# A two-layer trunk on one core: the adaLN products become steps of the first lap, and the expert steps are dealt anew

## The chip, the cores and the metric

The kernel runs on one core of a Trainium2 chip. The metric is the device time of one execution in microseconds. A change of less than 0.5% (about 20 us here) can't be told from none.

## The reference, cut to what matters

A trunk of two layers over 512 tokens of width 1024. Each layer has a token mixer (GLA, sparse attention and RWKV-7 side by side, merged by gates) and an expert mixer (PEER). Both are modulated by one conditioning vector `c`:

```python
cond = jax.nn.silu(c)                                   # (1, 1024)
for l in range(2):
    mod = cond @ w_ada[l] + b_ada[l]                    # (1024) x (1024, 6144): 25.2 MB of weights a layer
    sh_m, sc_m, gt_m, sh_f, sc_f, gt_f = jnp.split(mod, 6, axis=-1)
    h = _rms(x, g_norm_mix[l]) * (1.0 + sc_m) + sh_m
    ...                                                 # three branches from one projection of h
    x = x + gt_m * (merged @ w_out[l])
    h2 = _rms(x, g_norm_ffn[l]) * (1.0 + sc_f) + sh_f
    x = x + gt_f * _peer(h2, w_q, sub_keys, u, v)       # 8 heads x 16 experts a token: u and v rows gathered
return _rms(x, g_final)
```

Nothing of `mod` depends on `x`: both layers' products can be made at any time after `c` is there.

## The kernel before

**Laps.** The 512 tokens are two halves of 256. A lap is one layer's trunk (norm, three branches, merge, output projection, second norm, routing) for one half: laps 0 and 1 are the halves of layer 0, laps 2 and 3 those of layer 1. The routing names 256 sets of 128 expert rows; set by set, POOL gathers 128 rows of 8 KB (1.05 MB) into one of six row buffers `row` (L1941), DVE forms the dot products (L1526), ACT the gate (L1094 to L1098), and PE sums the weighted rows (L617). I call this one expert step. The experts of lap n run beside the trunk of lap n + 1, and those of lap 3 alone at the end, which I call the tail.

**Order.** Everything in an engine's queue is in program order. Where expert steps stand in it is set by the tables `STEPS`, one string per lap and engine: the trunk's code calls `turns.place()` at each of its waits and bank openings, and the next digit of the string says how many steps are issued there. `turns.rest()` at a lap's end issues what is left, so a lap's 256 expert steps are always done before the next lap starts. The routing of half of the previous lap's sets is itself inside the expert steps (`PIECES`: sets 0 to 10, 16 to 37 and 40 to 61 carry pieces of it on DVE); the RWKV part of a lap may start only after the last piece.

**Weights.** SP brings the trunk's weights through three buffers `weights` in the order of `lap_blocks` (L67), each of about 1 MB, each waiting until PE has used the one three before.

**adaLN.** `conditioning(g, ...)` (PE at L678 to L695, ACT at L1141, DVE `modulation` at L1570) makes 512 of the 6144 outputs. Two 1 MB blocks of `w_ada` come through the `weights` ring, PE multiplies them in 4 strips (L686, 8 instructions a group of two blocks), ACT copies the bank (L1144), and PE turns the row into four columns (L693). In laps 0 and 2 twelve groups stand in the trunk's order: four before the first norm can be applied, two after the first projection, and six among the RWKV projections. In laps 1 and 3 there is none.

**Lap sections.** For the tables below a lap is cut at DVE's first instruction of: RWKV's core (L1697), its output (L1755), the merge (L1867), the attention's logits (L1892), the output projection's sum (L1912) and the next lap. I call the sections A to F.

## Time and profile before

| | |
|---|---|
| median of 3 runs | 4129.56 us (4129.32 to 4144.49) |
| span of the profiled execution | 4126.0 us, 3.6 us less than the median |
| first gather of laps 0, 1, 2, 3's experts | 672.4, 1561.6, 2528.6, 3421.6 us |
| so lap 0 | 672.4 us |
| lap 1, lap 2, lap 3 | 889.2, 967.0, 893.0 us |
| tail | 704.4 us |
| busy | PE 76%, DVE 60%, ACT 39%, POOL 27% of the span |
| moved | 1315.65 MB, of it 1073.8 by gathers |

The profiled execution's own time is that of its span and what lies around it; the page gives only the span, so the difference of 3.6 us to the median is carried along. The lap times are distances between first gathers: a gather waits for the routing of its half, which is the last thing a lap's trunk does.

### The profile page before, as it was taken

What the parts mean: (1) busy time and instruction counts of PE and PEld (TensorE: products, weight loads), DVE (VectorE), ACT (ScalarE), POOL (GpSimd) and SP (SyncE); (2) the same over time, 40 slices, a digit from 0 to 9 for tenths busy, and PEclk for the clock granted to TensorE, in tenths of its full rate; (3) what the DMA queues carried; (4) which work ended last, traced back from release to release, by engine and by line L of the source; (5) the groups of instructions that cost most, each with busy time, mean ns of one, the idle gap of its engine ahead of it and who ended that gap; (6) DMA issues with size and microseconds to landing.
All of it is one profiled execution on the core that took longest, in us unless ns stands there. A gap on an engine that the chain in (4) does not pass through costs nothing.

```text
span 4126.0 us, 64511 instructions
## 1 busy us (share of the span) xinstructions
PE 3133.2 (76%) x22584; PEld 1950.6 (47%) x22584; DVE 2479.2 (60%) x6208; ACT 1629.4 (39%) x4703; POOL 1110.2 (27%) x1028
## 2 busy tenths in 40 slices
PE   7788988658989886758989887658989884445444
PEld 4576776325556563425556555325556561111111
DVE  2332317987468557677555548987468548955544
ACT  2214124534553534334463434434553533333333
POOL 0000001234233312224332321334333312443332
PEclk8769998769989996859889997769989995555555
DMA  7302435889989978989899996889989976999997
GB/s 257 115 1 89 125 118 220 324 345 377 371 354 417 388 294 335 355 314 377 344 360 386 370 396 230 339 338 375 370 345 419 387 294 252 400 405 421 421 419 310
DMA packets 247588, 1315.65 MB, mean 319 GB/s; under 512 B 21216, under 2 KB 35168, under 8 KB 116192
## 3 DMA queue, kind: packets, MB, share of 16 engines
q0 software_dynamic: 147456, 1073.81, 65.0%
q1 hardware_dynamic: 99808, 237.72, 16.0%
q8 instruction: 180, 2.95, 0.3%
q14 instruction: 144, 1.18, 0.1%
HBM read 1309.34 MB, written 2.10 MB: 318 GB/s over the span
## 4 chain that ended last, share of the span: by engine, by line
PE 31%; DMA 21%; DVE 19%; issue 8%; ACT 8%; PEld 8%; DVEq 2%; ACTq 1%; PEldq 1%; POOL 1%; POOLq 0%; SPq 0%
DMA row<-uv,e_idx 14%; DVE row L1526 6%; PE bank L617 6%; PE bank L671 6%; PE bank L657 5%; PEld bank L657 3%; DMA weights<-w_in 3%; DMA weights<-w_ada 2%; PE bank L1002 2%; PE bank L934 2%; PEld bank L671 2%; PEld bank L934 2%; DVE reg L1424 1%; DVE reg L1419 1%; ACT e_diag L1098 1%
## 5 line engine op out<-in xcount | busy, mean ns | idle before, releaser
L1941 POOL DMA_INDIRECT row<-uv,e_idx x1024 | 1110.0, 1084 | 2978.7 <-PE bank L617 2078.9
L1526 DVE CUSTOM_DVE_ANT_0 row<-row,e_rep 128x1024 f32<-128x1024 f32 x1024 | 1239.4, 1224 | 721.9 <-DMA row<-uv,e_idx 672.3
L617 PE MATMUL bank<-row,e_diag 128*32 128x256 f32 x8192 | 824.5, 491 | 646.2 <-ACT e_diag L1098 608.2
L617 PEld LDWEIGHTS bank<-row,e_diag 128*32 128x32 f32 x8192 | 195.2, 123 | 1154.5 <-ACT e_diag L1098 910.8
L1094 ACT ACTIVATE e_ge<-e_dot 128x1 f32<-128x1 f32 x1024 | 206.2, 201 | 1176.6 <-DVE e_dot L1526 1158.5
L671 PE MATMUL bank<-hT,weights 128*128 128x256 f32 (+2 forms) x2176 | 533.3, 400 | 34.6 <-DMA weights<-w_in 19.5
L671 PEld LDWEIGHTS bank<-hT,weights 128*128 128x128 f32 (+2 forms) x2176 | 409.4, 193 | 159.1 <-issue 53.6
L657 PE MATMUL bank<-hT,weights 128*128 128x256 f32 x1536 | 366.6, 387 | 13.8 <-issue 12.8
L1098 ACT ACTIVATE e_diag<-mask,e_wg 128x32 f32<-128x32 f32 x1024 | 329.1, 321 | 75.4 <-issue 5.6
L1096 ACT ACTIVATE e_wg<-e_gate,e_ge 128x1 f32<-128x1 f32 x1024 | 301.5, 294 | 73.3 <-issue 3.1
L657 PEld LDWEIGHTS bank<-hT,weights 128*128 128x128 f32 x1536 | 280.7, 190 | 101.3 <-issue 66.1
L934 PE MATMUL bank<-reg,weights 128*128 128x256 f32 x768 | 186.8, 386 | 0.0
L934 PEld LDWEIGHTS bank<-reg,weights 128*128 128x128 f32 x768 | 141.7, 190 | 38.1 <-issue 21.0
L1867 DVE SCALAR_TENSOR_TENSOR reg<-reg,bank 128x256 f32<-128x256 f32 x96 | 40.3, 420 | 186.1 <-PEq L936 183.1
L1419 DVE MAX8 reg<-reg 128x8 f32<-128x128 f32 (+1 forms) x384 | 97.5, 322 | 61.3 <-ACTq L1368 57.9
L1002 PE MATMUL bank<-reg,weights 128*128 128x256 f32 x512 | 118.0, 387 | 3.0 <-issue 1.8
L1328 ACT ACTIVATE reg<-bank 128x256 f32<-128x256 f32 x96 | 36.7, 382 | 211.4 <-PE bank L657 211.0
L1424 DVE FIND_INDEX8 reg<-reg 128x8 uint32<-128x128 f32 (+1 forms) x384 | 118.7, 329 | 0.0
L1130 ACT ACTIVATE reg<-bank 128x256 f32<-128x256 f32 (+3 forms) x128 | 49.6, 388 | 173.5 <-PE bank L671 116.9
L686 PE MATMUL bank<-weights,condb 128*32 128x512 f32 x384 | 64.2, 767 | 59.3 <-DMA weights<-w_ada 56.4
L786 PEld LDWEIGHTS bank<-reg 64*64 64x64 f32 x2560 | 91.8, 148 | 35.3 <-ACTq L1244 18.2
L786 PE MATMUL bank<-reg 64*64 64x64 f32 x2560 | 105.1, 237 | 4.2 <-ACTq L1244 3.8
(270 smaller groups left out, 3836.8 us busy)
## 6 DMA issues: line engine op xcount, KB each, us to landing
weights<-w_ada SPq DMA_DIRECT2D x48, 1024.0 KB, 8.1
weights<-w_mac SPq DMA_DIRECT2D x64, 768.0 KB, 8.4
weights<-w_in SPq DMA_DIRECT2D x44, 1024.0 KB, 8.3
weights<-w_mb SPq DMA_DIRECT2D x32, 768.0 KB, 8.6
weights<-w_out SPq DMA_DIRECT2D x16, 1024.0 KB, 14.1
weights<-w_pq SPq DMA_DIRECT2D x16, 1024.0 KB, 6.2
row<-uv,e_idx POOLq DMA_INDIRECT x1024, 9.8
weights<-w_in SPq DMA_DIRECT2D x8, 1056.0 KB, 5.9
```

The lines of the kernel that those rows point to most:

```text
L617: last = mm(acc_ps[g % 2][c * QT:(c + 1) * QT, 0:2 * P], e_diag[:, n % RING, :], row[n % RING][:, D + c * 2 * P:D + (c + 1) * 2 * P], star ...
L657: last = mm(ps[:, 0:n], a, b, start=(i == 0), stop=(i == len(parts) - 1))
L671: last = mm(ps[p0:p0 + m, 0:SH], w[:, k, j:j + m], hT[:, 4 * kh + k, :], start=(kh == 0 and k == 0), stop=(kh == 1 and k == 3))
L786: last = mm(ps[b, i * 64:(i + 1) * 64], a_[b, x, :], b_[b, x, :], start=True, stop=True)
L934: last = mm(ps[:, 0:SH], w[:, 8 + k, :], y[:, k, :], start=(k == 0), stop=(k == 3))
L1002: last = mm(ps[:, 0:SH], w[:, k, j * P:(j + 1) * P], m_o[:, 4 * kh + k, :], start=(kh == 0 and k == 0), stop=(kh == 1 and k == 3))
L1094: A(e_ge[:, r:r + 1], e_dot[:, r:r + 1], ACT.Gelu)
L1096: A(e_wg[:, r:r + 1], e_gate[:, j:j + 1], ACT.Copy, scale=e_ge[:, r:r + 1])
L1098: A(e_diag[:, r, :], mask, ACT.Copy, scale=e_wg[:, r:r + 1]).then_inc(diag_ready, 1)
L1424: V.max_index(places[:, g, 8 * r:8 * r + 8], vals[:, g, 8 * r:8 * r + 8], src[:, g, :])
L1526: V.tensor_tensor_reduce(row[r][:, 0:D], row[r][:, 0:D], e_rep[g % 2], 1.0, 0.0, ALU.mult, ALU.add, e_dot[:, r:r + 1]).then_inc(dots, 1)
L1941: pool.indirect_dma_start(row[r], None, uv, bass.IndirectOffsetOnAxis(ap=e_idx[:, j:j + 1], axis=0)).then_inc(rows_landed[r], 16)
```

## The change

In the new kernel no adaLN block goes through the `weights` ring. POOL issues all 48 blocks of both layers (L1940 of the new file) into the six `row` buffers, which hold nothing until the first gather, each after PE has used the block six before. Groups 0 to 3 of layer 0 stay where they are in lap 0. The other 20 groups, 8 of layer 0 and all 12 of layer 1, are "steps" of lap 0, placed by a fourth string per engine. They use the two banks that the expert steps will use, and each waits until ACT has copied the one before. DVE adds the bias once per layer.

```diff
-    o = ada(0, 1, 2, 3) + [("rw3",)] + ada(4, 5) + two("rw1") + ada(6) + [("wa",)] + ada(7) + two("rw0") + ada(8) + two("rw2") + ada(9, 10, 11)
+    o = [("rw3",)] + two("rw1") + [("wa",)] + two("rw0") + two("rw2")
...
+        a_sum = [e_rep[0][:, 0:512], e_rep[0][:, 512:1024]]
+        condb = v3(e_rep[1][:, 0:KD * 32], KD)
...
+            def ada_strips(ps, n, done):
+                for kh in range(2):
+                    b = 2 * n + kh
+                    w = v3(row[b % RING], 4)
+                    pe.wait_ge(ada_landed[b % RING], 16 * (b // RING + 1))
+                    for k in range(4):
+                        last = mm(ps[32 * k:32 * k + 32, :], condb[:, 4 * kh + k, :], w[:, k, :], start=(kh == 0), stop=(kh == 1))
+                    last.then_inc(ada_used[b % RING], 1)
+                pe.drain().then_inc(done, 1)
...
+            def ada_steps():
+                for n in range(ADA_FIRST, L * ADA + 1):
+                    pe.wait_ge(ad_copied, n)
+                    if n < L * ADA:
+                        ada_strips(acc_ps[0], n, ad_filled)
+                        yield True
+                    if n > ADA_FIRST:
+                        if n - 1 == ADA:
+                            pe.wait_ge(mod_taken, 1)
+                        ada_columns(acc_ps[1][:, 4 * n - 4:4 * n], n - 1).then_inc(mod_filled, 1)
+                        yield True
...
-                turns = Turns(expert_steps(lap - 1), STEPS["PE"][lap - 1]) if lap else Turns()
+                turns = Turns(expert_steps(lap - 1) if lap else ada_steps(), STEPS["PE"][lap])
...
+            for b in range(2 * L * ADA):
+                l, g, kh = b // (2 * ADA), b // 2 % ADA, b % 2
+                if b >= RING:
+                    pool.wait_ge(ada_used[b % RING], b // RING)
+                pool.dma_start(v3(row[b % RING], 4), w_ada[l].rearrange("(k p) n -> p k n", p=P)[:, 4 * kh:4 * kh + 4, 512 * g:512 * (g + 1)])\
+                    .then_inc(ada_landed[b % RING], 16)
...
-        "1000000010020100020010010010010020001111101111110000220390000000r00001000002100000210000020000000000002001001100000000"
+        "1002327410011021001040000100001402101010410611000000021cb000001021001100000110000001000001000010000100100000040000000"
```

The last pair is the start of PE's string for lap 1. The strings of laps 1 and 2 are new on all engines. Those of lap 3 read almost as before. The number of expert steps that DVE's order has in each section, counted from the order of both programs:

| section | lap 1 before | lap 1 now | lap 2 before | lap 2 now |
|---|---|---|---|---|
| A, start to RWKV core | 61 | 73 | 61 | 76 |
| B, RWKV core | 54 | 64 | 58 | 66 |
| C, to the merge | 47 | 66 | 48 | 63 |
| D, to the logits | 35 | 23 | 27 | 24 |
| E, to the output sum | 43 | 30 | 36 | 27 |
| F, to the next lap | 16 | 0 | 26 | 0 |

In lap 3 no section's start stands more than 6 steps from where it was.

**Place 1: PE in lap 0, from the last RWKV projection to the RWKV core (L749, now L742).** Before, the last three adaLN groups, two blocks (L686) and a turn into columns (L693) each, stand between; the rows tell in which `weights` buffer each block lies:

```order
L686 MATMUL bank4<-weights2,condb 32x512 x4
L686 MATMUL bank4<-weights0,condb 32x512 x4
L693 MATMUL bank5<-sc,reg 128x1 x4
L686 MATMUL bank0<-weights1,condb 32x512 x4
L686 MATMUL bank0<-weights2,condb 32x512 x4
L693 MATMUL bank1<-sc,reg 128x1 x4
L686 MATMUL bank2<-weights0,condb 32x512 x4
L686 MATMUL bank2<-weights1,condb 32x512 x4
L693 MATMUL bank3<-sc,reg 128x1 x4
L693 MATMUL bank4<-sc,reg 128x1 x4
L657 MATMUL bank5<-reg,con 128x256
L657 MATMUL bank0<-reg,con 128x256
```

Now the last two groups ahead of the core, and the first behind its first instructions (L618 are the strips, L624 the columns, L673 the trunk's L657 of before); the blocks lie in the `row` buffers:

```order
L673 MATMUL bank2<-reg,con 128x256
L618 MATMUL bank6<-row2,e_rep1 32x512 x4
L618 MATMUL bank6<-row3,e_rep1 32x512 x4
L624 MATMUL bank7<-sc,e_rep0 128x1 x4
L618 MATMUL bank6<-row4,e_rep1 32x512 x4
L618 MATMUL bank6<-row5,e_rep1 32x512 x4
L624 MATMUL bank7<-sc,e_rep0 128x1 x4
L742 MATMUL bank3<-reg 128x256 x2
L742 MATMUL bank4<-reg 128x256 x2
L618 MATMUL bank6<-row0,e_rep1 32x512 x4
L618 MATMUL bank6<-row1,e_rep1 32x512 x4
L624 MATMUL bank7<-sc,e_rep0 128x1 x4
```

Of the 24 groups, 21 stand ahead of the core's first instruction (before: 12) and 3 within its first stage, the last behind the first L769 (the old L776).

**Place 2: PE at the start of lap 2, from the first norm's sum (L657, now L673).** Before, adaLN groups (L686, L693) alternate with expert steps (L617; L578 prepares the next unit's rows):

```order
L657 MATMUL bank<-hT,con 128x256 x8
L686 MATMUL bank<-weights,condb 32x512 x12
L617 MATMUL bank<-row,e_diag 32x256 x12
L686 MATMUL bank<-weights,condb 32x512 x4
L693 MATMUL bank<-sc,reg 128x1 x4
L617 MATMUL bank<-row,e_diag 32x256 x4
L686 MATMUL bank<-weights,condb 32x512 x4
L617 MATMUL bank<-row,e_diag 32x256 x8
```

Now the first projection (L712, the old L711) follows the norm at once, with expert steps (L606) between:

```order
L673 MATMUL bank<-hT,con 128x256 x8
L712 MATMUL bank<-hT,weights 128x256 x8
L606 MATMUL bank<-row,e_diag 32x256 x4
L712 MATMUL bank<-hT,weights 128x256 x8
L606 MATMUL bank<-row,e_diag 32x256 x8
L687 MATMUL bank<-hT,weights 128x256 x12
```

All adaLN rows are gone from lap 2.

**Place 3: PE in lap 1, from the output projection (L1002, now L995) to the second expert projection (L671, now L687).** Before, expert steps (L617) stand all through it:

```order
L1002 MATMUL bank<-reg,weights 128x256 x32
L617 MATMUL bank<-row,e_diag 32x256 x4
L1002 MATMUL bank<-reg,weights 128x256 x8
L617 MATMUL bank<-row,e_diag 32x256 x4
L1002 MATMUL bank<-reg,weights 128x256 x12
L617 MATMUL bank<-row,e_diag 32x256 x4
L1002 MATMUL bank<-reg,weights 128x256 x12
```

Now there is trunk work alone until the lap's end (L980 sums squares, L1014 scores, L1022 turns rows):

```order
L995 MATMUL bank<-reg,weights 128x256 x64
L980 MATMUL bank<-hT,con 128x256 x8
L687 MATMUL bank<-hT,weights 128x256 x32
L1014 MATMUL bank<-weights,reg 128x128 x8
L1022 MATMUL bank<-con,hT 128x128 x8
L687 MATMUL bank<-hT,weights 128x256 x32
```

The lap's expert steps have all moved ahead of the output projection; lap 2 reads the same.

## Rows read from the trace of the kernel before

**Rows 1.** The page, part 2: forty slices of the span, in tenths or GB/s.
```profile
DMA  7302435889989978989899996889989976999997
GB/s 257 115 1 89 125 118 220 324 345 377 371 354 417 388 294 335 355 314 377 344 360 386 370 396 230 339 338 375 370 345 419 387 294 252 400 405 421 421 419 310
```

**Rows 2.** The page, part 4: the chain that ended last, by engine.
```profile
PE 31%; DMA 21%; DVE 19%; issue 8%; ACT 8%; PEld 8%; DVEq 2%; ACTq 1%; PEldq 1%; POOL 1%; POOLq 0%; SPq 0%
```

**Rows 3.** Windows of laps 1 to 3: stretch, length, busy (count) per engine, PEclk, DMA share, GB/s.
```profile
672.40:890.00 217.60, 136.18 (x814) 72.07 (x814) 200.79 (x621) 104.22 (x275) 73.35 (x67) 0.71 0.89 348
890.00:1048.90 158.90, 132.28 (x1869) 88.00 (x1870) 114.31 (x222) 65.08 (x220) 59.53 (x53) 0.91 0.90 354
1048.90:1210.10 161.20, 143.45 (x840) 86.24 (x838) 87.68 (x174) 99.12 (x249) 53.19 (x48) 0.92 0.91 352
1210.10:1327.00 116.90, 112.32 (x692) 76.44 (x693) 92.93 (x189) 34.73 (x120) 37.09 (x35) 1.00 1.01 420
1327.00:1461.60 134.60, 120.11 (x807) 79.05 (x806) 77.34 (x164) 71.30 (x207) 45.37 (x42) 0.96 0.98 392
1461.60:1561.60 100.00, 82.76 (x480) 62.70 (x479) 58.24 (x191) 36.07 (x92) 14.67 (x13) 0.86 0.67 244
1561.60:1847.60 286.00, 184.84 (x1134) 100.83 (x1134) 204.34 (x643) 114.13 (x298) 75.29 (x67) 0.71 0.91 352
1847.60:2018.50 170.90, 147.18 (x1933) 96.05 (x1934) 120.00 (x233) 68.48 (x232) 64.83 (x57) 0.85 0.89 350
2018.50:2179.80 161.30, 145.98 (x866) 87.92 (x866) 85.03 (x170) 96.86 (x245) 56.13 (x49) 0.91 0.93 362
2179.80:2285.00 105.20, 100.33 (x581) 70.86 (x580) 56.94 (x128) 29.35 (x102) 27.56 (x26) 1.00 0.97 376
2285.00:2408.30 123.30, 106.18 (x689) 69.03 (x691) 62.85 (x149) 56.05 (x181) 39.80 (x38) 0.93 0.97 391
2408.30:2528.60 120.30, 97.24 (x584) 66.29 (x578) 71.16 (x215) 49.32 (x134) 22.41 (x22) 0.84 0.72 279
2528.60:3421.60 893.00, 730.02 (x5498) 464.15 (x5498) 631.87 (x1558) 405.96 (x1160) 283.86 (x256) 0.87 0.89 349
```

**Rows 4.** Chain of waits, 1560 to 1850 us: start, length, what.
```profile
...
1570.88 22.32 DMA weights<-w_ada
```

**Rows 5.** Waits of PE, 1561.6 to 1847.6 us: us in total, times, longest.
```profile
PE bank L686 <- DMA weights<-w_ada: 40.8, 9, 9.7
```

**Rows 6.** One line and one group: the experts' dot products, and the page's PE sums.
```profile
L1526 DVE CUSTOM_DVE_ANT_0 row<-row,e_rep x1024: 1162/1225/1296, 678.1 to 4099.5; 128x1024 f32<-128x1024 f32 x171
L1526 DVE DVE_READ_ACCUMULATOR2_ANT e_dot<- x1024: 75/82/85, 679.3 to 4100.6; 128x1 f32 x171
...
L617 PE MATMUL bank<-row,e_diag 128*32 128x256 f32 x8192 | 824.5, 491 | 646.2 <-ACT e_diag L1098 608.2
```

**Rows 7.** Windows of lap 0: its first stretch, and its last.
```profile
0.00:165.50 165.50, 120.78 (x562) 81.01 (x562) 39.70 (x107) 40.74 (x89) 0.20 (x4) 0.80 0.66 231
586.50:672.40 85.90, 68.89 (x345) 57.40 (x343) 39.41 (x162) 27.55 (x55) 0.00 (x0) 0.92 0.31 104
```

**Rows 8.** Timeline of PE: an adaLN group with its weights there, and the first L776.
```profile
129.74 1.92 PE L686 MATMUL bank<-weights,condb 128*32 128x512 f32 x16 [0.26 <-issue]
131.94 1.02 PE L693 MATMUL bank<-sc,reg 128*128 128x1 f32 x8 [0.28 <-issue]
...
173.95 1.12 PE L776 MATMUL bank<-reg 64*64 64x64 f32 x16 [0.66 <-DVEq L1722]
```

**Rows 9.** Waits of PE, 38.9 to 165.5 us.
```profile
PE bank L686 <- DMA weights<-w_ada: 11.4, 6, 3.5
PE bank L749 <- DVEq L1687: 9.2, 1, 9.2
```

**Rows 10.** The gathers' line L1941: duration ns min/median/max, and to landing.
```profile
L1941 POOL DMA_INDIRECT row<-uv,e_idx x1024: 932/937/2103, 672.5 to 4088.2; - x171
...
DMA to landing us min/median/max: 5.4/9.8/17.1
```

More of the change, by code:

```diff
@@ L64, with lap_blocks @@
 ADA = 12
[L67 to L70 removed]
+ADA_FIRST = 4
+def lap_blocks():
     def two(kind):
         return [(kind, kh) for kh in range(2)]
[L75 removed]
+    o = [("rw3",)] + two("rw1") + [("wa",)] + two("rw0") + two("rw2")
     o += two("gla0") + [("g2",)] + two("gla1") + two("gla2") + [("ga",)] + two("dsa") + [("iq",), ("uq",)]
@@ L79, in lap_blocks @@
     return o
-BLOCK_N = {(lap,) + b: n for n, (lap, b) in enumerate((lap, b) for lap in range(LAPS) for b in lap_blocks(lap % 2))}
+BLOCK_N = {(lap,) + b: n for n, (lap, b) in enumerate((lap, b) for lap in range(LAPS) for b in lap_blocks())}
 def rwkv_steps():
@@ L209, in lap_rows @@
     return [b for b in range(TH * h, TH * h + TH) if b > 0]
-BANK_ORDER = [lap_banks(lap % 2) for lap in range(LAPS)]
+BANK_ORDER = [lap_banks(lap) for lap in range(LAPS)]
 class Banks:
@@ L621, in expert_steps, with ada_columns @@
                 turn_unit(UNITS * e + UNITS - 1)
+            def ada_strips(ps, n, done):
[7 more added lines that the diff above has]
+                pe.drain().then_inc(done, 1)
+            def ada_columns(ps, n):
+                for j in range(4):
+                    last = mm(ps[:, j:j + 1], a_sum[n % 2][:, j * P:(j + 1) * P], sc[:, 4:5], start=True, stop=True)
+                return last
+            def ada_steps():
[9 more added lines that the diff above has]
+                        yield True
             pe.wait_ge(loaded, 16 * 5)
@@ L1100, in expert_steps, with ada_steps @@
                 unit_copy(UNITS * e + UNITS - 1)
+            def ada_steps():
+                for n in range(ADA_FIRST, L * ADA):
+                    act.wait_ge(ad_filled, n - ADA_FIRST + 1)
+                    A(a_sum[n % 2], acc_ps[0][:, :], ACT.Copy)
+                    act.drain().then_inc(ad_copied, 1)
+                    yield True
             act.wait_ge(loaded, 16 * 5)
@@ L1156, in norm @@
                     if w == 0:
-                        for g in range(4):
-                            conditioning(g)
+                        for g in range(ADA_FIRST) if lap == 0 else ():
+                            ps = full("ad", g)
+                            A(a_sum[g % 2], ps[:, :], ACT.Copy).then_inc(freed("ad", g), 1)
+                            act.drain().then_inc(ad_copied, 1)
                         turns.place()
@@ L1598, in _ @@
                     V.tensor_scalar(omka[:], cl("rwkv_k_a", 0, 4), -1.0, 1.0, ALU.mult, ALU.add)
-                modulation(0, 1, 2, 3)
-                gains(0, "g_norm_mix")
+                if lap == 0:
+                    for m in range(ADA_FIRST):
+                        ps = full("mod", m)
+                        V.tensor_tensor(modc[:, 4 * m:4 * m + 4], ps[:, 0:4], cl("b_ada", 4 * m, 4), ALU.add).then_inc(freed("mod", m), 1)
+                    dve.drain()
+                    gains(0, 0)
                 turns.place()
```

215 lines of the change are left out of this document (85 added, 130 removed).

## The prediction

> **What bounds the kernel now.** I read the slices first, then the chain, then windows cut at the laps' sections, then the waits of the stretch that the change empties. The slices [rows 1] show two regimes. In lap 0, the first 672 us, the DMA engines are loaded at the start and then stand at 0 to 4 tenths. From the first gather on they are at 8 or 9 tenths nearly everywhere, and a gather moves 1.05 MB, so transfers are the first suspect. The chain [rows 2] spreads over PE 31%, DMA 21% and DVE 19%: no engine bounds all of it. The windows [rows 3] say which does where. In section A of lap 1 (its first row, 217.6 us) DVE is busy 200.8 us: the routing pieces and dot products fill it. In B and C (158.9 and 161.2 us) the DMA share is 0.90 and 0.91 at 354 and 352 GB/s, so full engines would move 354/0.90 = 393 and 352/0.91 = 387 GB/s. In D PE is busy 112.3 of 116.9 us, and the DMA share is 1.01. F (100.0 us) has slack everywhere, with a DMA share of 0.67. Lap 3 takes 893 us and lap 1 889. Lap 2, with the same expert steps, takes 967.
>
> **Lap 2, section A: what goes.** It takes 286.0 us where lap 1's takes 217.6 with the same 61 steps [rows 3]. The chain of that stretch names why: 22.3 us of waiting for a single block of w_ada [rows 4]; PE itself waits 40.8 us for them [rows 5], and the three-buffer ring holds the trunk's own weights behind them. Without adaLN I take lap 1's 217.6 us as the base. Now 76 steps stand there instead of 61. DVE is the bound, and a step costs it 1.225 + 0.082 = 1.31 us [rows 6]: 15 x 1.31 = 19.7. So 237.3 us, which is 48.7 less.
>
> **The other sections.** Expert steps have moved forward. I cost each section of laps 1 and 2 by whichever binds: DMA (bytes of before, plus or minus 1.05 MB a step, at the section's full-share rate) or PE (busy of before, plus or minus 824.5/1024 = 0.81 us a step [rows 6]), with 2 to 3 us of gaps. All from [rows 3]:
> - Lap 1 A: +12 steps on DVE, +15.7.
> - Lap 1 B: 158.9 us x 354 = 56.3 MB, +10 steps = 66.7 MB, at 393 GB/s 169.8 us: +11.
> - Lap 1 C: 56.7 MB, +19 steps = 76.7 MB, at 387 GB/s 198 us: +37.
> - Lap 1 D: -12 steps. PE 112.3 - 9.7 = 102.6, with gaps 105: -12.
> - Lap 1 E: -13 steps. PE 120.1 - 10.5 = 109.6, with gaps 112: -22.
> - Lap 1 F: no step left. Lap 0 shows the same section alone, 85.9 us [rows 7]: -14.
> - Lap 2 B: 59.8 MB, +8 steps = 68.2 MB at 393: 173.5 us, +3. C: 58.4 MB, +15 steps = 74.1 MB, at 362/0.93 = 389: 190.5 us, +29. D: -3 steps, -2. E: 106.2 - 7.3 = 98.9, with gaps 102: -21. F: 120.3 to 85.9, -34.
>
> Lap 1: 15.7 + 11 + 37 - 12 - 22 - 14 = +16. Lap 2: -48.7 + 3 + 29 - 2 - 21 - 34 = -74. The weak point of this is the sum of per-section bounds: it says that moving steps forward costs lap 1 time, since F then leaves the DMA engines idle for 86 us. The other bound is that a lap keeps its mean rate whatever the deal is: lap 1 then stays at 889, and lap 2 comes down to about lap 3's 893, which is -74 for both together instead of -58. If on top the forward deal lifts the mean DMA share of both laps from about 0.9 to 0.95, it is another 5% of some 1800 us, -90. I take the sum of sections, -58, since it rests on rows of each, and keep the range open downwards.
>
> **Lap 0: what comes.** 24 blocks of layer 1, 25.2 MB, must now arrive in lap 0, and the steps' places mean that all 48 are used ahead of or just behind the RWKV core's start [place 1 of the change], which stands at 165.5 us. Up to there 165.5 x 231 = 38.2 MB were moved, at a share of 0.66, so 350 GB/s full [rows 7]. With 25.2 MB more it is 63.4 MB, 181 us at that rate. The last block is used behind the trunk's first L776, which ended at about 175 us [rows 8], so the transfers alone make lap 0 about 6 us longer. PE: a group costs 1.92 + 0.26 + 1.02 + 0.28 = 3.5 us [rows 8]. 9 more stand ahead of the core: +31. PE's waits for w_ada, 11.4 us, go with the six-buffer ring, and the 9.2 us before L749 take two groups in [rows 9]. Left: +11. The 3 groups inside the core cost 10 us, half of which I put in PE's short waits there: +5. So +6 by transfers and +16 by PE, which go on at the same time. PE's is the less sure of the two, since a group that comes ahead of its place costs nothing where PE waits anyway; I take +10. ACT's 20 copies of 0.6 us and DVE's two additions lie in engines that are busy 41 and 40 of these 165.5 us [rows 7]. The rest of lap 0 is the same code, lap 3 nearly so, and the tail is untouched.
>
> What no row shows is a plain transfer issued by POOL. A gather takes POOL 0.94 us, 2.10 at most [rows 10], for 128 rows of 8 KB; a block of w_ada is 512 rows of 2 KB. Lower bound: as cheap as a gather, hidden, nothing; it could even gain 5 us, six buffers being deeper than three. Upper bound: four times a gather, 3.75 us, so 48 in 180 us, no later than the transfers' own 181; or the page's first-slice rate of 257 GB/s [rows 1], 63.4 MB in 247 us, +66 over my +10. I take the lower end, since up to six are issued ahead of need, and keep the upper for the range.
>
> POOL can be held up at an issue: the gathers' rows show 1.2 us between median and maximum [rows 10]. If DVE's work held it for all of the 39.7 us in which DVE is busy in lap 0's first stretch [rows 7], and nothing covered that, the sum would be 40 us more; I put it under the third rival. The Trainium skill (SBUF — State Buffer, section "SBUF: two separate sides") has a rule that speaks for it and against the change: while VectorE runs an operation in one of its two-port modes GpSimd cannot write descriptors, and the transfer should be issued from SP or ACT. By that rule the time would be up to 4122 instead of 4082; no row here shows a plain transfer of POOL, so the trace does not decide it.
>
> **Sum.** 4126.0 + 10 + 16 - 74 = 4078.0 for the span. The median is 3.6 us over the span: 4081.6, said as 4082.
>
> **The rivals.**
> - *The forward deal pays.* The steps moved to A and C fill transfer time that stands idle there now. For: the DMA share is only 0.89 to 0.91 in A, B and C, and D shows 1.01 beside a full PE. Against: A, which DVE fills. The sum is the -74 of the mean-rate bound, a third of the -90 above it, and +10: 4126 - 74 - 30 + 10 + 3.6 = 4036.
> - *The forward deal costs, and nothing comes back.* Place: C of both laps, where 19 and 15 more gathers sit in front of the trunk's projections; D to F don't shrink, because there the trunk waits for its own chain of PE, ACT and DVE. Lap 1 +15.7 + 11 + 37 = +64, lap 2 -48.7 + 3 + 29 = -17, lap 0 +10: +57, 4187. It is slower from the point where D to F give back less than 36 us of the 105 I count. Against: PE is busy 112.3 of 116.9 us in D, 0.81 us a step, and F without steps is on record in lap 0 at 85.9.
> - *POOL's transfers are slow.* Place: the blocks after the sixth, for which PE waits in lap 0. Lap 0 +76 instead of +10: 4082 + 66 = 4148. For: never seen here, and four times the rows of a gather. Against: even 3.75 us a block keeps up.
> - *The change does less than it says*: if layer 1's modulation were late, lap 2 would wait; but its last step is forced out by lap 0's end, 900 us earlier. No chance given.
>
> **Chances.** The bound of 0.5% is 20.6 us: faster means below 4109, slower above 4150. Forecast (4058 to 4109) 0.50; the forward deal pays (4005 to 4058) 0.26; a loss of some tens of us that no section shows alone (4109 to 4135) 0.10; POOL held up or slow (4115 to 4160) 0.08, a quarter of it over 4150; cost without return (4150 to 4190) 0.06. Faster 0.50 + 0.26 = 0.76, within 0.10 + 0.06 = 0.16, slower 0.06 + 0.02 = 0.08. For 8 in 10: 4030 to 4125, leaving out about 0.08 below and 0.12 above. The forecast's own range is 4058 to 4109.
>
> **What would show it.** The first gather of lap 0's experts at 682 us (672.4 before); lap 1 then 905 us, lap 2 893, lap 3 893 and the tail 704, each from first gather to first gather. Section A of lap 2 near 237 us, without any wait for w_ada. C of lap 1 near 198 us with a DMA share near 1, F near 86 with a share near 0.3. In lap 0, PE's waits for the w_ada blocks after 100 us total less than 20 us; if POOL is slow they total 60 or more and its own rows say why. The forecast is wrong if A of lap 2 stays over 255 us, or if lap 1 moves by more than 30 us either way.

## The result and the profile after

The changed kernel takes 4151.86 us, the median of 18 runs (4140.05 to 4160.7), beside 4138.0 for the kernel before, also of 18 runs, on the same chip. The ratio is 1.0039, with a 95% interval of 1.0026 to 1.0052: within 0.5% of before, and on its slower side. The forecast was 4082, with a range of 4030 to 4125. It was wrong.

The page of the changed kernel: slices of the span in tenths and GB/s, and the chain that ended last by engine, against [rows 1, 2].

```profile
span 4158.7 us, 64452 instructions
...
DMA  9602435999999955999999956888989986999997
GB/s 358 253 2 88 124 117 202 362 369 368 384 400 380 359 207 206 379 372 361 368 391 396 356 202 230 320 350 335 362 350 369 370 346 240 400 408 419 421 420 310
...
PE 30%; DVE 24%; DMA 18%; issue 9%; ACT 7%; PEld 7%; DVEq 2%; ACTq 2%; PEldq 1%; POOL 0%; POOLq 0%; SPq 0%
```

The GB/s row shows longer plateaus at 360 to 400 and holes (207 206, 202 230) where F of laps 1 and 2 holds no gather. DVE has gone from 19 to 24% of the chain.

Windows of the changed kernel by section, A to F of laps 1, 2 and 3 in turn (length, busy time and count of PE, PEld, DVE, ACT, POOL, then granted clock, DMA share, GB/s). They answer to [rows 3]:

```profile
681.10:919.00 237.90, 143.43 (x910) 73.75 (x912) 216.15 (x646) 123.35 (x317) 87.95 (x78) 0.73 0.92 358
919.00:1101.80 182.80, 156.92 (x1976) 102.10 (x1974) 126.55 (x241) 72.75 (x250) 71.94 (x64) 0.81 0.95 378
1101.80:1297.20 195.40, 164.40 (x1018) 93.95 (x1017) 112.31 (x214) 124.53 (x319) 72.41 (x65) 0.87 0.99 398
1297.20:1401.70 104.50, 99.01 (x563) 69.01 (x562) 78.67 (x164) 23.75 (x84) 23.89 (x25) 1.00 0.93 358
1401.70:1532.50 130.80, 114.23 (x728) 80.22 (x727) 61.33 (x137) 59.90 (x166) 27.59 (x26) 0.93 0.74 280
1532.50:1620.10 87.60, 70.67 (x344) 58.92 (x342) 39.24 (x163) 27.56 (x55) 0.00 (x0) 0.90 0.31 102
1620.10:1855.60 235.50, 146.86 (x940) 74.03 (x940) 219.34 (x654) 120.37 (x323) 91.50 (x80) 0.74 0.95 374
1855.60:2049.10 193.50, 155.39 (x2018) 103.02 (x2017) 129.74 (x249) 74.80 (x260) 72.94 (x66) 0.81 0.93 365
2049.10:2240.30 191.20, 159.68 (x1010) 92.44 (x1009) 103.62 (x201) 117.72 (x298) 72.82 (x64) 0.90 0.99 394
2240.30:2341.40 101.10, 97.21 (x567) 71.52 (x566) 52.90 (x118) 25.15 (x89) 25.58 (x24) 1.00 0.90 352
2341.40:2453.60 112.20, 94.49 (x587) 64.73 (x586) 51.40 (x132) 50.49 (x157) 27.01 (x24) 0.91 0.82 325
2453.60:2541.70 88.10, 70.89 (x344) 59.07 (x343) 39.32 (x161) 28.64 (x56) 0.02 (x1) 0.90 0.31 102
2541.70:2761.50 219.80, 129.69 (x788) 72.92 (x788) 200.73 (x620) 93.34 (x261) 70.76 (x64) 0.73 0.87 337
2761.50:2933.30 171.80, 149.42 (x1895) 97.45 (x1896) 115.50 (x223) 67.57 (x231) 63.86 (x56) 0.80 0.88 337
2933.30:3115.30 182.00, 160.10 (x953) 98.51 (x951) 94.81 (x186) 98.87 (x259) 58.63 (x53) 0.92 0.92 352
3115.30:3227.10 111.80, 99.16 (x581) 66.74 (x580) 85.49 (x177) 29.96 (x107) 33.18 (x30) 0.95 0.95 373
3227.10:3369.50 142.40, 120.91 (x815) 80.07 (x814) 75.65 (x162) 69.99 (x204) 43.59 (x43) 0.95 0.96 374
3369.50:3465.90 96.40, 81.19 (x504) 62.59 (x502) 60.26 (x195) 43.85 (x110) 12.03 (x12) 0.91 0.56 216
```

| us | before | after | forecast |
|---|---|---|---|
| lap 0 | 672.4 | 681.1 | 682 |
| lap 1 | 889.2 | 939.0 | 905 |
| lap 2 | 967.0 | 921.6 | 893 |
| lap 3 | 893.0 | 924.2 | 893 |
| tail | 704.4 | 692.8 | 704 |

In lap 2, what was to go has gone: A takes 235.5 us instead of 286.0. PE's waits for blocks of w_ada there, 40.8 us [rows 5], are gone as well. Its waits for ACT's part of the expert steps (`e_diag`) have grown in their place, from 34.4 to 81.6 us in total. First this wait before, 1561.6 to 1847.6 us, then after, 1620 to 1856 us, and below them PE's waits for blocks in lap 0, 0 to 168 us:

```profile
PE bank L617 <- ACT e_diag L1098: 34.4, 14, 5.0
```
```profile
PE bank L606 <- ACT e_diag L1091: 81.6, 39, 7.5
```
```profile
PE bank L618 <- DMA row<-w_ada: 8.2, 5, 2.9
```

What ate the gain lies in B and E of laps 1 and 2, which came out longer than forecast, and in B, C and E of lap 3, which was forecast to stay. Lap 1 lost 50 us, where the forecast had 16 and had named 30 as the sign of being wrong, and lap 3 lost 31.

### The profile page after: what moved, and what is told of

It reads as the page before. It is cut to its first block, busy times and chain, and to the rows that moved or that the text cites. A ratio compares the mean times of both kernels' runs of the same rounds, so it can differ in the third digit from the quotient of the medians.

```text
span 4158.7 us, 64452 instructions
## 1 busy us (share of the span) xinstructions
PE 3123.0 (75%) x22584; PEld 1953.3 (47%) x22584; DVE 2477.4 (60%) x6188; ACT 1651.4 (40%) x4728; POOL 1149.8 (28%) x1076
## 4 chain that ended last, share of the span: by engine, by line
PE 30%; DVE 24%; DMA 18%; issue 9%; ACT 7%; PEld 7%; DVEq 2%; ACTq 2%; PEldq 1%; POOL 0%; POOLq 0%; SPq 0%
DMA row<-uv,e_idx 16%; DVE row L1515 9%; PE bank L606 5%; PE bank L687 5%; PE bank L673 4%; PEld bank L673 4%; PE bank L995 3%; DVE reg L1413 2%; PEld bank L927 2%; DVE reg L1408 2%; PE bank L927 1%; PE bank L779 1%; DVE reg L1418 1%; ACT e_diag L1091 1%; ACT e_wg L1089 1%
## 5 line engine op out<-in xcount | busy, mean ns | idle before, releaser
L606 PE MATMUL bank<-row,e_diag 128*32 128x256 f32 x8192 | 827.1, 499 | 766.0 <-ACT e_diag L1091 734.2
L606 PEld LDWEIGHTS bank<-row,e_diag 128*32 128x32 f32 x8192 | 202.7, 124 | 1289.7 <-ACT e_diag L1091 1023.0
L687 PE MATMUL bank<-hT,weights 128*128 128x256 f32 (+2 forms) x2176 | 528.0, 399 | 28.6 <-ACT hT L1159 23.4
L687 PEld LDWEIGHTS bank<-hT,weights 128*128 128x128 f32 (+2 forms) x2176 | 410.3, 193 | 148.0 <-issue 49.1
L673 PE MATMUL bank<-hT,weights 128*128 128x256 f32 x1536 | 363.2, 386 | 18.0 <-issue 16.9
L673 PEld LDWEIGHTS bank<-hT,weights 128*128 128x128 f32 x1536 | 281.4, 190 | 99.3 <-issue 63.4
L779 PE MATMUL bank<-reg 64*64 64x64 f32 x2560 | 115.7, 251 | 11.7 <-ACTq L1233 11.3
L779 PEld LDWEIGHTS bank<-reg 64*64 64x64 f32 x2560 | 102.2, 162 | 40.8 <-ACTq L1233 20.0
L995 PE MATMUL bank<-reg,weights 128*128 128x256 f32 x512 | 113.1, 381 | 4.5 <-DVEq L1862 3.5
```

Of the source, the lines that this page charges most:

```text
L606: last = mm(acc_ps[g % 2][c * QT:(c + 1) * QT, 0:2 * P], e_diag[:, n % RING, :], row[n % RING][:, D + c * 2 * P:D + (c + 1) * 2 * P], star ...
L673: last = mm(ps[:, 0:n], a, b, start=(i == 0), stop=(i == len(parts) - 1))
L687: last = mm(ps[p0:p0 + m, 0:SH], w[:, k, j:j + m], hT[:, 4 * kh + k, :], start=(kh == 0 and k == 0), stop=(kh == 1 and k == 3))
L779: last = mm(ps[b, i * 64:(i + 1) * 64], a_[b, x, :], b_[b, x, :], start=True, stop=True)
L995: last = mm(ps[:, 0:SH], w[:, k, j * P:(j + 1) * P], m_o[:, 4 * kh + k, :], start=(kh == 0 and k == 0), stop=(kh == 1 and k == 3))
```

## The experiments

"Steps" are the experts' steps, counted by gathered sets; the expectations call them slots, and the sections stretches. The step tables of laps 1 and 3 of the kernel before fit the changed one as they are. For lap 2 the counts at the places of the removed adaLN were added to the next place that is left ("folded"). Lap times are of each kernel's profiled execution.

### The old deal, all laps

```diff
 STEPS["PE"][1]
-        "1002327410011021001040000100001402101010410611000000021cb000001021001100000110000001000001000010000100100000040000000"
+        "1000000010020100020010010010010020001111101111110000220390000000r00001000002100000210000020000000000002001001100000000"
...
```

> The changed kernel with the step tables of before for laps 1, 2 and 3 (for lap 2 with the counts of the removed adaLN places added to the next place that is left). The adaLN products stay in lap 0, their weights stay in the row buffers. Theory A, the new deal of the expert steps ate the gain: lap 0 stays near 681, lap 1 falls from 939 to about 889, lap 2 to about 918 (967 less the 49 of stretch A; 905 to 930), lap 3 from 924 to about 893, tail from 693 to about 704; in all about 4085 (4065 to 4110), faster than both. Theory B, the moved adaLN and its transfers cost later too, whatever the deal: laps 1 and 3 stay near 939 and 924 and the whole at 4140 to 4160. Between them, 4115 to 4135: the deal is a part only, and the sections say which.

Measured: 4086.95 us (4077.82 to 4088.9), 0.9876 of before, interval 0.9849 to 0.9903: faster, and by more than the 0.5% that counts here. Windows of its laps 1, 2 and 3, each from first gather to first gather:

```profile
681.30:1577.90 896.60, 733.83 (x5498) 467.46 (x5498) 631.29 (x1557) 410.26 (x1162) 287.40 (x257) 0.87 0.90 351
1577.90:2486.90 909.00, 734.19 (x5490) 466.04 (x5490) 598.22 (x1519) 407.57 (x1179) 279.31 (x257) 0.86 0.89 347
2486.90:3380.50 893.60, 729.02 (x5498) 462.78 (x5498) 631.32 (x1557) 405.71 (x1160) 286.43 (x256) 0.87 0.89 349
```

Laps 896.6, 909.0, 893.6, lap 0 681.3, tail 706.4. Theory A holds and theory B falls: the moved adaLN costs lap 0 9 us and saves lap 2 58 us. The new deal cost what was missing. The old deal has the lowest time of those kernels that compute the whole.

Of the 58 us, 56 come from A of lap 2, 286.0 before and 229.7 here, with the same 61 steps:

```profile
1577.90:1807.60 229.70, 139.31 (x846) 76.46 (x846) 202.18 (x628) 107.56 (x286) 72.63 (x67) 0.74 0.86 329
```

The same windows of the kernel before (laps 1 and 2; lap 3 is in [rows 3]) and of the changed one: the three new tables bring the same rows at a lower mean share.

```profile
672.50:1561.60 889.10, 727.10 (x5498) 464.51 (x5498) 631.20 (x1556) 410.51 (x1162) 283.15 (x256) 0.88 0.90 354
1561.60:2528.60 967.00, 781.75 (x5778) 490.99 (x5778) 600.31 (x1535) 414.18 (x1191) 286.03 (x256) 0.85 0.90 352
```

```profile
681.10:1620.10 939.00, 748.67 (x5530) 477.96 (x5530) 634.25 (x1563) 431.86 (x1189) 283.79 (x256) 0.85 0.86 336
1620.10:2541.70 921.60, 724.52 (x5458) 464.80 (x5458) 596.33 (x1513) 417.17 (x1182) 289.87 (x257) 0.85 0.87 342
2541.70:3465.90 924.20, 740.47 (x5530) 478.28 (x5530) 632.44 (x1559) 403.57 (x1170) 282.05 (x256) 0.86 0.87 337
```

### One lap's old table at a time, and the new table alone in the kernel before

The edit is the one above for lap 1, 2 or 3 only. In the fourth kernel the new string of lap 3 stands in the kernel before.

> The changed kernel with the table of before for lap 1 alone. Theory A (the deal of lap 1 costs what lap 1 lost): lap 1 falls by about 50 (939 to 889), laps 2 and 3 stay at 922 and 924, in all about 4100 (4090 to 4115). Theory B (lap 1 is long because of what lap 0 now does): lap 1 stays above 925 and the whole above 4135. If the laps are coupled (what lap 1 leaves undone falls to lap 2), lap 2 grows by a part of the 50.

> The changed kernel with the table of before (folded as in the kernel with all three old tables) for lap 2 alone. If the laps add up, lap 2 falls from 922 to about 909, laps 1 and 3 stay at 939 and 924, the whole at about 4139 (4152 less the 13; 4130 to 4148). If the new table of lap 2 was the good one and only those of laps 1 and 3 bad, lap 2 stays or grows, and the whole is at 4150 or more.

> The changed kernel with the table of before for lap 3 alone. Theory A: lap 3 falls from 924 to about 893, the tail rises from 693 to 704, in all about 20 less than the changed kernel: 4132 (4120 to 4140), and PE's granted clock in stretch B of lap 3 returns from 0.80 to about 0.90. Theory B (lap 3 is long for another reason, a buffer or the clock that the earlier laps left): no change, 4150, and the clock in B stays at 0.80.

> The kernel before with the changed kernel's table for lap 3 alone, nothing else. Theory A: lap 3 grows from 893 to about 924, with B 159 to 172, C 166 to 182 and E 134 to 142, the tail shrinks from 704 to 693, in all about 20 more: 4158 (4145 to 4168). Theory B: the table does nothing by itself, lap 3 stays at 893 and the whole at 4138.

| kernel | us | ratio to before, interval | laps 1, 2, 3, tail |
|---|---|---|---|
| old lap 1 | 4114.78 | 0.9950, 0.9930 to 0.9971 | 893.0, 936.1, 912.8, 694.2 |
| old lap 2 | 4143.17 | 1.0021, 1.0000 to 1.0042 | 938.4, 909.0, 927.4, 695.9 |
| old lap 3 | 4137.73 | 1.0009, 0.9990 to 1.0027 | 939.0, 921.9, 902.8, 706.0 |
| before, new lap 3 | 4138.21 | 1.0014, 0.9991 to 1.0037 | 888.1, 974.6, 923.8, 693.1 |

Each lap is shorter with its own old table: lap 1 by 46 us, lap 2 by 13 and lap 3 by 21. The laps are not quite independent, though: behind the old table of lap 1, lap 2 with its new table took 936.1 us, 243.1 of it in A, where it took 921.5 to 921.9 in three executions behind the new one. Whether this is coupling or the scatter of one execution was not separated. Lap 3 in the same execution was 11 us shorter than in the changed kernel with the same table, 9 of it in B. In the kernel before, the new table made lap 3 31 us longer and the tail 11 shorter. The ratios add up to the old deal's within their intervals: against 1.0039 the three give 0.0089, 0.0018 and 0.0030, together 0.0137, and all at once 0.0163. Lap 1's table is thus the costliest. For lap 3, 20 us of net loss were expected of the whole; the ratios show 12 us with the old table against the changed kernel, and 0.0014 +- 0.0023 (6 us, give or take 10) in the kernel before, so those profiled executions overstate it.

The expectation on the clock missed. With the old table B of lap 3 took 158.9 us in the kernel before, at a granted clock of 0.90, and in the changed kernel with lap 3's table old (its window):

```profile
2758.60:2927.30 168.70, 146.77 (x1869) 96.97 (x1870) 114.44 (x222) 65.37 (x220) 59.58 (x53) 0.81 0.87 334
```

With the new table, first where lap 1's table is old, then where lap 2's is:

```profile
2723.90:2886.50 162.60, 139.09 (x1895) 90.83 (x1896) 115.41 (x223) 67.44 (x228) 63.49 (x55) 0.87 0.92 357
```
```profile
2743.90:2920.60 176.70, 155.46 (x1895) 101.97 (x1896) 115.49 (x224) 67.59 (x231) 61.18 (x56) 0.77 0.87 328
```

The same instructions take 158.9 or 168.7 us, and 162.6 or 176.7, and the time goes with the granted clock: a mean between TensorE's two levels, where 1.00 is 2.4 GHz and 0.50 is 1.2. In all of them PE had been 58 to 62% busy in the section before, at 0.70 to 0.72. At 0.87 the section takes 162.6 us with the new table, and 160.2 and 160.6 with the old one in two kernels further down. So of the +13 us in B of the changed kernel's lap 3 some 3 us are the table's at an equal clock, and most of the rest goes with its execution's clock, 0.80. What sets that clock was not found, nor whether the table has a part in it: the four kernels with the new table of lap 3 stand at 0.77 to 0.87, seven with the old one at 0.81 to 0.90.

### The price of a step, by section

In the old deal's kernel ten steps are shifted, on PE, ACT and DVE alike and evenly over the two sections, with no other order changed: lap 1 from E to B, lap 3 from D to C; in a second kernel lap 1 from F to A, lap 3 from E to B.

```diff
 STEPS["PE"][1]
-        "1000000010020100020010010010010020001111101111110000220390000000r00001000002100000210000020000000000002001001100000000"
+        "1000000010020100020010010010010020001111101111110000220390000000r00001000002100000310000030000000000001001002200000000"
...
```

> The kernel with all three old tables (4087), with ten expert slots shifted and no other order changed: in lap 1 from stretch E to B (the shift grows evenly over B and goes back evenly over E, on PE, ACT and DVE alike), in lap 3 from D to C. Theory P, a step has a price by stretch (1.6 to 1.9 us where A, B or C take one more, 1.0 back in D, 0.3 in E): lap 1 B 164 to about 182, E 134 to 131, lap 897 to 912; lap 3 C 167 to 183, D 117 to 107, lap 894 to 900; in all about 4108 (4100 to 4118). Theory Q, a step costs the same wherever it stands, and the changed kernel lost by the order within the stretches: both laps stay within 4 us, 4087.

> As the shift of ten slots just described, but in lap 1 from stretch F to A, and in lap 3 from E to B. Theory P (1.7 us for one more in A, 0.8 back in F, 1.8 in B, 0.3 back in E): lap 1 A 217 to 234, F 100 to 92, lap 897 to 906; lap 3 B 159 to 177, E 134 to 131, lap 894 to 909; in all about 4111 (4100 to 4120). Theory Q: 4087, no lap moves by more than 4 us.

Measured: 4132.93 us (ratio 1.0005, 0.9986 to 1.0024) and 4129.57 (1.0000, 0.9978 to 1.0022), so 43 to 46 us by the medians, and 51 to 53 by the ratios, for shifting 20 of 768 steps. Windows of the first kernel: B and E of lap 1, then B, C and D of lap 3. Laps 1 and 3 have the same shape, so B of lap 3 shows the section unshifted.

```profile
895.70:1084.20 188.50, 145.93 (x1941) 94.14 (x1942) 126.48 (x242) 72.53 (x250) 67.26 (x62) 0.86 0.89 349
...
1374.20:1496.00 121.80, 110.42 (x711) 75.95 (x710) 63.84 (x143) 62.62 (x175) 34.65 (x32) 0.97 0.91 354
...
2722.90:2883.10 160.20, 137.75 (x1869) 91.66 (x1870) 114.47 (x221) 65.20 (x220) 64.92 (x53) 0.87 0.90 352
2883.10:3076.80 193.70, 161.65 (x944) 95.83 (x943) 101.17 (x195) 106.69 (x279) 64.44 (x57) 0.87 0.91 356
3076.80:3186.10 109.30, 102.35 (x588) 73.20 (x589) 80.42 (x167) 26.42 (x91) 27.00 (x26) 1.00 0.92 347
```

Against the old deal's own sections (A 217.0, B 163.7, C 165.4, D 116.8, E 133.8, F 99.9 in lap 1; A 218.9, B 159.3, C 167.0, D 116.9, E 133.8 in lap 3), with the second kernel's A 241.4, F 95.7, B 185.8 and E 121.6:

| ten steps | us | per step |
|---|---|---|
| more in A | +24.4 | 2.4 |
| more in B | +24.8, +26.5 | 2.5 to 2.7 |
| more in C | +26.7 | 2.7 |
| fewer in D | -7.6 | 0.8 |
| fewer in E | -12.0, -12.2 | 1.2 |
| fewer in F | -4.2 | 0.4 |

Theory P holds in direction and theory Q falls; but my sizes were too small on the side that costs, and E gives back four times what I had read from the changed kernel. C also grew by 7 us behind the fuller B with the same 47 steps, in both kernels (172.7 for 165.4 in lap 1, 173.7 for 167.0 in lap 3), which the table leaves out. Each row of the table is one or two executions, and B with equal instructions varied by some 10 us with the granted clock, so it is good to about 0.5 us a step, by my estimate.

### Is the price the transfer's?

In the first of these two kernels each gather brings 4 KB a row instead of 8. The kernel leaves out half of the experts' data, and the unchanged indices now name half-rows, so its output is not the reference's; instructions and their order are the same.

```diff
-                    pool.indirect_dma_start(row[r], None, uv, bass.IndirectOffsetOnAxis(ap=e_idx[:, j:j + 1], axis=0)).then_inc(rows_landed[r], 16)
+                    pool.indirect_dma_start(row[r][:, 0:D], None, uv.rearrange("n (a b) -> (n a) b", a=2), bass.IndirectOffsetOnAxis(ap=e_idx[:, j:j + 1], axis=0)).then_inc(rows_landed[r], 16)
```

> The kernel with ten slots shifted from E to B in lap 1 and from D to C in lap 3, but each gather brings rows of 4 KB instead of 8 KB (half of each row of the expert table, the other half of the row buffer keeps old values: the expert's result is not the reference's). Every instruction of PE, ACT, DVE and POOL stays, only the bytes of the gathers halve. Theory T, in A, B and C a slot costs its transfer (1.05 MB at 350 to 400 GB/s, 2.6 to 3.0 us; measured 2.5 to 2.7 for one more): B and C shrink, and the ten more slots cost less than half of what they did: B of lap 1 at most 10 us over B of lap 3, C of lap 3 at most 10 over C of lap 1. Theory W, a slot costs PE, DVE and ACT time beside the trunk: B and C stay within 10 us of 188 and 160, 173 and 194, and the differences stay at 25 and 20.

Measured, in two runs: 3900.36 us, 0.9436 of before (0.9401 to 0.9471). B and C of lap 1, then of lap 3:

```profile
881.80:1058.10 176.30, 146.73 (x1941) 95.27 (x1942) 126.13 (x242) 72.22 (x250) 70.09 (x62) 0.84 0.58 184
1058.10:1224.00 165.90, 150.88 (x880) 91.42 (x878) 88.54 (x175) 99.83 (x251) 59.88 (x49) 0.90 0.64 213
...
2654.30:2809.90 155.60, 134.20 (x1869) 89.26 (x1870) 114.14 (x222) 65.16 (x220) 65.94 (x53) 0.89 0.57 178
2809.90:2984.40 174.50, 155.05 (x944) 91.83 (x942) 100.88 (x196) 106.76 (x279) 65.64 (x57) 0.91 0.67 229
```

Each theory is right in one place. In C ten more steps cost 8.6 us instead of 21.0 (193.7 against 172.7): there the price is mostly bytes. In B they still cost 20.7 instead of 28.3, at a DMA share of 0.58: there it is mostly the engines'. A part of the 20.7 can be clock, since the fuller B had 0.84 and the other 0.89 (0.86 and 0.87 with full rows). And of the 234 us by which the span is shorter than that of the same kernel with full rows, 140 are the tail's (563.6 against 704.0): the transfers bound the tail, but the laps only loosely. The three laps give 27, 28 and 31 us for half of their bytes.

### The other way, and a level lap 2

Lap 2 of the old deal has 26 steps in F where laps 1 and 3 have 16. One kernel shifts five of them to D and five to E; another adds shifts of eight steps backward, lap 1 from B to E, lap 3 from C to E.

```diff
 STEPS["PE"][2]
-        "0100000000000030111000010000000000000000010006121101211010010101010101010101010101001010101010200010101010000011021000"
+        "0100000000000030111000010000000000000000010006121101211020010101010201010101010201001010102020200010300010000012011000"
...
```

> The kernel with all three old tables (4087), and in lap 2 five slots shifted from stretch F to D and five more from F to E (D 27 to 32, E 36 to 41, F 26 to 16), as laps 1 and 3 have it. By the prices measured with shifts of ten in laps 1 and 3: F gives back 1 to 2 us a slot where it holds many (118 with 26 slots, 98 with 16), D takes 0.8 and E 1.2 a slot: F 118 to about 100, D 105 to 109, E 123 to 129, lap 2 909 to about 901, in all about 4079 (4072 to 4086). If the folded table's order is as good as any (a slot has one price in D, E and F), lap 2 stays at 909.

> As the kernel with five and five slots shifted in lap 2, and in laps 1 and 3 eight slots shifted the other way: in lap 1 from B to E (B 54 to 46, E 43 to 51), in lap 3 from C to E (C 47 to 39, E 43 to 51). If the price of a slot is the same in both directions (2.5 in B, 2.7 in C, 1.2 in E), laps 1 and 3 shrink by 10 to 12 each and the whole is about 4057. If E is full (its transfers' share is 0.98), E takes 2.5 us or more for one more and the laps stay or grow: 4079 or more.

Measured: 4094.4 us (0.9906, 0.9879 to 0.9933) and 4141.97 (1.0026, 1.0010 to 1.0042). The first is no better than the old deal, and its lap 2 is 7 us longer, not 8 shorter; the second is worse by 1.5%. D, E and F of lap 2 in the first:

```profile
2135.40:2250.40 115.00, 104.58 (x627) 73.77 (x626) 63.63 (x140) 32.75 (x117) 33.13 (x31) 0.99 1.00 403
2250.40:2381.10 130.70, 105.88 (x714) 68.56 (x716) 68.03 (x157) 59.86 (x196) 45.53 (x41) 0.95 0.96 386
2381.10:2490.70 109.60, 88.54 (x512) 63.65 (x506) 59.02 (x195) 40.96 (x104) 12.24 (x14) 0.86 0.59 223
```

Five more in D cost 9.6 us and five more in E 7.9, ten fewer in F gave 8.2. In the second, B and E of lap 1, then C and E of lap 3:

```profile
895.00:1054.50 159.50, 133.57 (x1797) 90.26 (x1798) 104.51 (x205) 58.06 (x195) 48.10 (x45) 0.85 0.80 300
...
1347.00:1501.90 154.90, 134.63 (x897) 89.51 (x896) 86.86 (x179) 77.00 (x229) 55.11 (x49) 0.92 0.99 394
...
2897.90:3053.00 155.10, 138.59 (x776) 85.14 (x774) 77.74 (x157) 93.05 (x224) 46.70 (x40) 0.91 0.84 318
...
3170.30:3323.10 152.80, 132.36 (x897) 86.41 (x896) 86.99 (x181) 77.23 (x229) 52.01 (x49) 0.94 0.99 399
```

E +21.1 and +19.0 us for eight (2.4 to 2.6 each), B -4.2 for eight (0.5), C -11.9 for eight (1.5). C of lap 1, with its 47 steps unchanged, took 174.9 us, 9.5 more than in the old deal. So around the old deal a section has two prices: 1.6 to 2.7 us for a step more, 0.4 to 1.5 us back for a step less. Both were measured in B, C, D and E (for D the one in lap 2 and the other in lap 3). E behaves as the expectation for a full section had it: its DMA share is 0.98 with 43 steps and 0.99 with 51, and a step more costs 2.4 to 2.6 us, near what its 1.05 MB need at 394 to 399 GB/s, 2.6 to 2.7.

For B and C a rival was not tested: that a step has one price both ways, some 1.6 to 2.1 us, and that a shift costs 5 to 9 us on top because it disturbs an order that fitted. The sums of B, C and E in laps 1 and 3 come out that way as well. C with unchanged numbers, longer by 3 to 10 us in four shifted laps, speaks for it; the five steps more in E of lap 2, at 1.6 us each and nothing on top, against it. By either account a shift out of the old deal is a loss.

### adaLN later in lap 0

```diff
 STEPS["PE"][0]
-        "0000000000010103000000510000022001000000010020301000300000000030400020020000010002",
+        "0000000000010103000000510000022001000000010000000000000000000000000000000000000000000000000000000000000000000000000000"
...
```

> The kernel with all three old tables, with layer 1's adaLN groups 1 to 11 dealt into stretches C, D and E of lap 0 instead of A and the start of B (groups of layer 0 and the first of layer 1 stay). If stretch A of lap 0 is held by the weights' transfers (their share is 0.97 there) it shrinks from 168 to 140 or less, B from 145 to 141, and C to E grow by less than that: in all 4087 less 10 to 20. If A is held by the chain of the trunk and layer 0's products, as before the change (166 us at a DMA share of 0.65), A stays at 160 to 168 and C to E grow by the PE time of the groups: 4087 or up to 20 more.

Measured: 4097.09 us (0.9921, 0.9892 to 0.9951), no better than the old deal. Lap 0 took 687.2 us instead of 681.3: A 151.7 (167.9) and B 135.6 (145.3) shrink by 26, C 130.1 (113.4), D 96.6 (87.2) and E 86.6 (79.6) grow by 33. Neither expectation fits alone. A is shorter than 160, but that it was held by the transfers isn't shown: PE's busy time there fell by 23 us with the eight groups that left (135.6 to 112.2), and its waits for blocks stayed (8.2 and 8.6). Taken out of A and B, the eleven groups gave back 2.4 us each, and put into C to E they cost 3.0: those sections hide no more of a group's PE time than A and B did.

### Equal numbers, new order

The old and new tables of lap 3 differ little in numbers: 61, 54, 47, 35, 43, 16 steps against 61, 55, 52, 29, 42, 17. In the changed kernel the new table of lap 3 is stretched until its sections hold the old numbers (B 1 and C 5 fewer, D 6 and E 1 more, F 1 fewer); the order within them stays.

```diff
 STEPS["PE"][3]
-        "100010000020010011002000002000000000014030010305000900002000d40a100001000210000020010001000000000010100010100100000100"
+        "100010000020010011002000002000000000014030010305000900002000d40a100001000210000010010001000000000010100010100100000100"
...
```

> The changed kernel with its own table for lap 3 stretched so that each stretch holds as many slots as in the kernel before (61, 54, 47, 35, 43, 16 where the changed kernel has 61, 55, 52, 29, 42, 17), the new order inside the stretches kept; laps 1 and 2 untouched. Theory N, the numbers by stretch set the time: lap 3 falls from 924 to about 903 (what the old table gave in this place) or less, C 182 to 167, E 142 to about 136. Theory O, the order inside the stretches does: C falls by the price of five slots (13) at most, D grows by 5, B and E stay at 172 and 142, and lap 3 stays at 915 or more.

Measured: 4173.55 us (1.0114, 1.0079 to 1.0150), 22 us over the changed kernel by the medians and 31 by the ratios. In the profiled execution, the fastest of the six, lap 3 takes 930.4 us: A 219.3, B 173.5, C 165.2, D 125.5, E 147.6, F 99.3. C is where the old order has it (165 to 167). D is 8.7 us and E 14.4 us longer than with the old table and the same numbers. The chain of waits by line in this kernel, first over D, then over E:

```profile
by line: PE bank L673 29.4%; DMA row<-uv,e_idx 18.3%; PE bank L927 12.1%; PE bank L606 9.3%; issue 6.0%; DVE row L1515 4.6%; PEldq L929 4.5%; PE bank L574 1.6%; ACT e_wg L1089 1.4%; DVEq L1859 1.4%; PE bank L567 1.4%; ACT e_diag L1091 1.3%;
...
by line: DMA row<-uv,e_idx 26.3%; PE bank L673 11.1%; PE bank L995 7.4%; DVE row L1515 6.7%; issue 6.3%; PE bank L606 4.1%; ACT reg L1327 3.8%; ACT reg L1338 3.2%; ACT e_diag L1091 2.9%; PE bank L927 2.7%; DVE reg L1882 2.6%; PE bank L961 2
```

and over E of the changed kernel with the old table of lap 3:

```profile
by line: PE bank L673 22.8%; PE bank L927 11.3%; DMA row<-uv,e_idx 8.8%; PE bank L606 8.2%; ACT reg L1327 7.9%; PE bank L995 6.8%; issue 5.6%; ACT L1087 3.9%; ACT e_diag L1091 3.6%; ACT e_wg L1089 3.3%; ACT L1327 2.9%; ACT reg L1338 2.7%; P
```

A gathered row is on the chain for 26% of E instead of 9. DVE's waits for rows in E, with the stretched new table and with the old one:

```profile
DVE row L1515 <- DMA row<-uv,e_idx: 53.7, 30, 4.1
```
```profile
DVE row L1515 <- DMA row<-uv,e_idx: 36.6, 27, 3.1
```

A gather can only be issued when PE has summed the row six steps back. With steps in bunches the six buffers empty and fill together, and the trunk's products behind a step in the queue wait for a row on its way. In D, 8 of the 34 distances between dot products' starts are under 1.6 us with the new order, and none with the old. Theory O holds for D and E in that the numbers alone do not bring the old time back; that the bunches are the reason is read from these waits, not tested by itself. One more reservation: stretching also shifts steps against the trunk's instructions, so a part of this loss, and of the 930 against the changed kernel's own 924, may be the stretching's.

## Why the prediction was wrong, step by step

- **Lap 0, +10: right in size (+8.7), with some luck.** The same lap 0 took 669.8 to 681.3 us in the ten other kernels that have it in this form, and the one of before took 672.4 and 676.1 us, so the +10 is at the upper end of what the runs show. Its parts did not come as summed: ahead of the core +2.2 us instead of +11, in the core's section +4.7 for +5, and +2.0 in F, where nothing was expected. PE's waits for blocks total 8.2 us. POOL's plain transfers, for which no row stood, are no trouble. Their line in the changed kernel, durations in ns min/median/max, and time to landing:

```profile
L1940 POOL DMA_DIRECT2D row<-w_ada x48: 748/751/951, 1.3 to 169.1; - x48
...
DMA to landing us min/median/max: 5.9/11.3/23.5
```

  They are as cheap as a gather's issue [rows 10], the lower bound that I took. The third rival is out: 951 ns at most, while DVE was busy for 38.5 of the first 167.7 us. What the Trainium skill says of POOL's being kept from writing descriptors while VectorE runs a two-port operation (SBUF — State Buffer, "SBUF: two separate sides") shows nowhere in the durations of these 48. The rule itself is hardly tested: of the f32 copies, the kind that it names, DVE's trace has four in this stretch, of 0.36 us at most, and one of them stood beside an issue, which took 751 ns like the others.
- **A of lap 2, 237.3: right in size (235.5), by two errors that cancel.** The base was to be lap 1's 217.6 us; with the 61 steps and no adaLN, A of lap 2 took 229.7 us with the old table and 227.9 where only lap 2's table is old. The 15 steps were to cost 19.7 us and cost 6 to 8: DVE was busy 202.2 of the 229.7 us, and 219.3 of 235.5 with them, so most of their time fell into its idle time. The folded table may make that base a little worse than need be; no run shows 217.6. A of lap 1 came out at 237.9 for 233.3: its 12 steps took 1.7 us each. Shifts of the old table make it 2.4, so DVE's own time is only a lower bound for a step there.
- **C, D and F of laps 1 and 2: right.** C 195.4 and 191.2 for 198 and 190.5, at a DMA share of 0.99, which the sum had as full; the half rows confirm that bytes are the larger part of the price there. D 104.5 and 101.1 for 105 and 103; F 87.6 and 88.1 for 85.9.
- **B: the first step that failed.** I wrote "56.3 MB, +10 steps = 66.7 MB, at 393 GB/s 169.8 us: +11" and for lap 2 +3. It came to +24 and +23. The bound by bytes alone is too low a price for B: around the old deal ten steps there cost 25 to 28 us, and 21 with half of the bytes. Steps stand inside the chain of the RWKV core's small products and take turns with them on PE, ACT and DVE; that this is the reason is argued, what is shown is that bytes are the smaller part. A section with a DMA share of 0.90 looks bound by transfers, and wasn't. In lap 1 some of the miss is clock, 0.81 after and 0.91 before: in the kernel of equal numbers, whose lap 1 is the changed kernel's, B took 176.2 us at a clock of 0.89 and a share of 0.98, so there the bytes come near to binding, 17 of the 24 us remain, and about 7 go with the clock. In lap 2 B took 193.0 to 197.9 us in four executions, and clock explains little of its +23.
- **E: the second.** "PE 120.1 - 10.5 = 109.6, with gaps 112: -22" came to -4, and -21 in lap 2 to -11. Thirteen even steps fewer would give back some 16 (1.2 each, measured from 43 to 33), not 22; the other 12 us of lap 1 I put to the new order, which in lap 3 costs E 14 us at equal numbers. No run tests that in lap 1. I had counted steps and read no bunches.
- **"Lap 3 nearly so": the third.** No section's start moved by more than 6 steps, and I took that for no change. It cost 31 us of lap 3 against 11 of the tail in the profile, and by the ratios about 12 us in the changed kernel and 6, give or take 10, in the kernel before.
- **The choice at the end.** The sum gave -58 for laps 1 and 2; they gave +4. The result lies in the range of the rival "costs, and nothing comes back", which got 0.06, but its mechanism holds only for E: D to F of both laps gave back 76 of the 105 us, more than the 36 that it allowed. "The forward deal pays", which got 0.26, had steps in A and C fill idle transfer time; the mean share of the laps went down instead, from 0.90, 0.90 and 0.89 to 0.86, 0.87 and 0.87. The base was low by 8 us, too: 4129.56 from three runs, 4138.0 from 18. That the old deal came out at 4087, near the forecast of 4082, is luck: the sum had 68 us for emptying A of lap 2 of adaLN, where 56 came, and put the new deal at a loss of 10.
